# A decoder layer on eight cores: the sequence divided once at token 1152, with one program for each half

**Trace summary.** One profiled execution on the slowest core, in us unless ns is written; L12 is line 12 of the kernel. 1 busy time (PEld: TensorE's weight loads), 2 busy tenths in 40 slices (PEclk: granted clock), 3 DMA queues, 4 the chain that ended last, 5 costly groups with the idle time before them and its releaser, 6 DMA issues.

```text
span 1258.3 us, 21422 instructions; the slowest of 8 cores (1248.3 to 1258.3 us)
## 1 busy us (share of the span) xinstructions
PE 1171.3 (93%) x7900; PEld 645.8 (51%) x7900; DVE 578.1 (46%) x1270; ACT 378.4 (30%) x495; POOL 102.1 (8%) x196
## 2 busy tenths in 40 slices
PE   2798989999999999998999998999999999999996
PEld 1354544776444458765777544544444444444442
DVE  5573657434833322367554666633333333331443
ACT  3442444332011003555555555411111111111211
POOL 1010100110100110000000000110111011000000
PEclk9798889999999999999999999999999999999998
DMA  9947976663273364022020324264665586407543
GB/s 239 226 58 145 194 197 141 112 111 85 77 134 79 68 123 100 26 37 58 27 60 27 60 35 68 40 94 69 101 91 79 99 134 99 87 16 167 201 145 123
DMA packets 51365, 126.85 MB, mean 101 GB/s; under 512 B 5824, under 2 KB 12096, under 8 KB 48064
## 3 DMA queue, kind: packets, MB, share of 16 engines
q0 software_dynamic: 27648, 62.93, 33.1%
q1 hardware_dynamic: 23328, 62.44, 16.1%
q10 hardware_dynamic: 288, 0.11, 0.0%
HBM read 171.33 MB, written 17.04 MB: 150 GB/s over the span
## 4 chain that ended last, share of the span: by engine, by line
PE 81%; DVE 7%; DMA 5%; ACT 3%; issue 3%; DVEq 0%; SPq 0%; ACTq 0%
PE ps L1135 18%; PE ps L654 13%; PE ps L686 13%; PE ps L1184 9%; PE ps L522 5%; PE ps L803 5%; PE ps L1145 4%; PE ps L1139 4%; PE ps L774 3%; PE ps L891 3%; DMA zoz<-xt 2%; PE ps L568 2%; DVE zoz L847 1%; DMA r<-usc 1%; ACT uT L448 1%
## 5 line engine op out<-in xcount | busy, mean ns | idle before, releaser
L1135 PE MATMUL ps<-hTo,wring 128*128 128x512 bf16 x1024 | 226.2, 379 | 0.0
L172 POOL DMA_DIRECT2D wring<-wp x176 | 93.4, 548 | 946.8 <-PE ps L774 305.9
L522 PE MATMUL ps<-hTo,wring 128*128 128x384 bf16 x768 | 142.9, 351 | 21.7 <-DVE wring L529 14.0
L1135 PEld LDWEIGHTS ps<-hTo,wring 128*128 128x128 bf16 x1024 | 100.2, 98 | 120.5
L784 ACT ACTIVATE r<-ps 128x1024 bf16<-128x1024 f32 (+1 forms) x128 | 122.8, 968 | 89.7 <-PE ps L774 87.2
L1152 ACT ACTIVATE zoz<-zoz 128x512 f32<-128x512 f32 x64 | 40.2, 629 | 279.2 <-DVE zoz L1150 279.2
L654 PE MATMUL ps<-wring,hTo 128*128 128x256 bf16 x1024 | 122.3, 275 | 1.2 <-PE ps L774 1.2
L522 PEld LDWEIGHTS ps<-hTo,wring 128*128 128x128 bf16 x768 | 79.1, 105 | 84.0 <-issue 40.5
L803 PE MATMUL ps<-r 128*128 128x129 bf16 x1216 | 101.0, 220 | 17.8 <-DVE small L827 7.9
L686 PE MATMUL ps<-hTo,wring 128*128 128x512 bf16 x512 | 111.8, 379 | 0.0
L654 PEld LDWEIGHTS ps<-wring,hTo 128*128 128x128 bf16 x1024 | 97.1, 99 | 21.9 <-issue 10.6
(11 more groups left out here) (132 smaller groups left out, 1124.1 us busy)
## 6 DMA issues: line engine op xcount, KB each, us to landing
wring<-wp POOLq DMA_DIRECT2D x176, 256.0 KB, 7.8
r<-usc SPq DMA_DIRECT2D x32, 287.2 KB, 6.8
zoz<-xt SPq DMA_DIRECT2D x16, 512.0 KB, 6.4
hTx<-wop POOLq DMA_DIRECT2D x8, 1024.0 KB, 17.4
hTo<-xr SPq DMA_DIRECT2D x8, 1024.0 KB, 7.1
out<-hTo SPq DMA_DIRECT2D x16, 512.0 KB, 3.3
r<-xo SPq DMA_DIRECT2D x10, 768.0 KB, 8.0
ks<-r SPq DMA_DIRECT2D x32, 128.0 KB, 2.2
```

Source lines behind the costliest of these rows:

```text
L172: eng.dma_start(out=it[1][0], in_=it[1][1]).then_inc(self.dsem[it[2]], 16)
L522: t.op('pe', lambda e, dc=dc, x=x: e.matmul(bank(2 * par + x, 384), lhsT=w[:, dc, 128 * x:128 * x + 128], rhs=hTo[:, dc, 384 * g:384 * g + ...
L1135: t.op('pe', lambda e, dc=dc, k=k, w=w, o=o, cs=cs, tg=tg: e.matmul(o[k], lhsT=w[:, dc, cs], rhs=rhs512(dc, tg), start=(dc == 0), stop=(dc ...
```

**Timings so far.**

- median of 3 runs: 1261.04 us (1258.35 to 1328.14)
- profiled execution: 1259.89 us; span of its slowest core 1258.3 us
- spans of the 8 cores: 1248.3 to 1258.3 us
- TensorE matmul (PE) busy: 1171.3 us, 93%, 7900 matmuls
- VectorE (DVE) busy: 578.1 us, 46%
- ScalarE (ACT) busy: 378.4 us, 30%
- GpSimd (POOL) busy: 102.1 us, 8%
- DMA: 126.85 MB, mean 101 GB/s
- chain that ended last: PE 81%, DVE 7%, DMA 5%, ACT 3%, issue 3%

**Reference program.**

```
h = rms_norm(x);  q,k,v,z_a,u_glu,z_c,ga,gc = split(h @ w_in)     # 11264 columns
# attention: 8 heads, two softmax maps each (dim 64), causal, partial rotary on q and k
a = softmax(q1 k1) - lam * softmax(q2 k2);  o = a @ v             # value dim 128 per head
y_attn = (rms_norm(o) * (1 - lam_init) * silu(z_a)) @ w_o_attn
# convolution: 1024 channels, 31 taps, causal
u = glu(u_glu + b);  u = layer_norm(depthwise_conv(u));  u = silu(u) * silu(z_c)
y_conv = u @ w_pw2 + b_pw2
out = x + rms_norm((sigmoid(ga) * y_attn + sigmoid(gc) * y_conv) @ w_out)
```

**Modification.** The sequence is cut once. The core with half 0 owns tokens 0 to 1151 and needs no others: no halo (the first 32 columns of uT are zeroed), no hTx, K and V for 1152 tokens. The core with half 1 owns tokens 1152 to 2047, with one halo of 32, and loads and projects the 1152 earlier tokens for K and V. The block lists, group widths and buffers differ, so the kernel holds two complete programs; each engine loads a register from a one-element input and branches. Attention slots are pairs of 128-token tiles or one tile, with whole tiles of keys up to the diagonal; the masking bias is gone. Groups of moving columns are 384 wide on half 0, and 288, 320, 384 or 448 on half 1. The weight ring has four slots throughout (R1 and the GLU buffers that lay in the fourth have places of their own). Postponed VectorE operations of attention are taken 6 per step on half 0, 4 on half 1, as before.

```diff
+def emit(nc, half_d, progs):
...
+    def run(e, eng):
+        half = eng.value_load(half_d[0:1, 0:1])
+        with eng.If(half < 1):
+            progs[0].run(e, eng)
+        with eng.Else():
+            progs[1].run(e, eng)
...
-LAST = {0: 2, 1: 2, 2: 2, 12: 14, 13: 14}
-FSLOT = (1, 2, 0, 3)
+LAST = {0: 2, 1: 2, 2: 3, 12: 15, 13: 15}
...
+class Half:
+
+
+    def __init__(self, half):
+        self.half = half
+        if half == 0:
+            self.first, self.no, self.halo, self.nx = 0, 1152, 0, 0
+            self.xg = ((0, 384), (384, 384), (768, 384))
+            self.xtg = ()
+            self.fg = ((0, 384), (384, 384), (768, 384))
+            self.slots = ((0, 2), (2, 2), (4, 2), (6, 2), (8, 1))
+            self.rate = 6
+        else:
+            self.first, self.no, self.halo, self.nx = 1152, 896, 32, 1152
+            self.xg = ((0, 288), (288, 320), (608, 320))
+            self.xtg = ((0, 280), (280, 280), (560, 280), (840, 280))
+            self.fg = ((0, 448), (448, 448))
+            self.slots = ((0, 1), (1, 2), (3, 2), (5, 2))
+            self.rate = 4
...
+        self.kg = [(self.halo + c, n, self.first + c, True) for c, n in self.fg]
+        if self.nx:
+            self.kg += [(c, 384, c, False) for c in (0, 384, 768)]
+
+    def steps(self):
+
+        out = []
+        for si, (q0, nq) in enumerate(self.slots):
+            t0 = self.first // 128 + q0
+            lst = []
+            if nq == 2:
+                lst.append([(t0, 0, 256, 0, True), (t0 + 1, 128, 128, 256, True)])
+                lst += [[(k, 0, 256, 0, False), (k + 1, 0, 256, 256, False)] for k in range(0, t0, 2)]
+            else:
+                r = t0 % 4
+                ent = [(t0 - r + i, 0, 128, 128 * i, False) for i in range(r)] + [(t0, 0, 128, 128 * r, True)]
+                lst.append(ent)
+                lst += [[(k + i, 0, 128, 128 * i, False) for i in range(4)] for k in range(0, t0 - r, 4)]
...
-                for tg in range(2):
+            for tg, (c0, n) in enumerate(H.fg):
...
+    for i in range(2, NT):
...
-        for i in range(2, 8):
```

More of the change, by code:

```diff
@@ L155, in check, with run, _ @@
                     e, ptr[e], len(self.prog[e]), self.prog[e][ptr[e]][:3]))
[L157 to L193, removed]
+    def run(self, e, eng):
+        sem = self.sem[e]
+        for it in self.prog[e]:
+            if it[0] == 'wait':
+                k = it[1]
+                eng.wait_ge(self.sem[k] if k in self.sem else self.dsem[k], it[2])
+            elif it[0] == 'op':
+                ins = it[1](eng)
+                if it[2]:
+                    ins.then_inc(sem, 1)
+            else:
+                eng.dma_start(out=it[1][0], in_=it[1][1]).then_inc(self.dsem[it[2]], 16)
+def emit(nc, half_d, progs):
+    for t in progs:
+        t.check()
+    def run(e, eng):
[4 more added lines that the diff above has]
+            progs[1].run(e, eng)
+    with nc.Block() as block:
+        @block.tensor
+        def _(eng):
+            run('pe', eng)
+        @block.scalar
+        def _(eng):
+            run('act', eng)
+        @block.vector
+        def _(eng):
+            run('dve', eng)
+        @block.gpsimd
+        def _(eng):
+            run('pool', eng)
+        @block.sync
+        def _(eng):
+            run('sp', eng)
 def panel_cols():
@@ L234, in build @@
[L234 to L237, removed]
+    half_d = dram("half", [1, 1], I32)
+    io = {"xf": dram("xf", [S * D], F32),
+          "xr": dram("xr", [1152, D], F32),
+          "wp": dram("wp", [44, 128, 4096], F32),
+          "wop": dram("wop", [8, 128, 4096], F32),
+          "wout": dram("wout", [8, 128, 4096], F32),
+          "cf": dram("cf", [128, CF_N], F32),
+          "cw": dram("cw", [128, CW_N], F32),
+          "cb": dram("cb", [128, CB_N], BF16),
+          "cst": dram("cst", [5, 128, 896], F32),
+          "wvec": dram("wvec", [128, D], F32),
+          "out": dram("out", [1152, D], F32, kind="ExternalOutput"),
+          "usc": dram("usc", [8, 128, 1184], BF16, kind="Internal"),
+          "ks": dram("ks", [8, 128, S], BF16, kind="Internal"),
+          "qs": dram("qs", [8, 128, 1152], BF16, kind="Internal")}
@@ L290, in build @@
[L290 to L331, removed]
-        accs = [f32v(r1, 43264 + 2080 * k, 516).rearrange("p (b c n) -> p b c n", b=2, c=2) for k in range(2)]
@@ L364, in build @@
-        loaded = set()
-        def load_upto(k):
-            for n in range(k + 1):
-                if n < P_F and n not in loaded:
-                    loaded.add(n)
-                    load_panel(n, n % 3)
-        def panel(k):
-            load_upto(LAST.get(k, k + 2))
-            slot = k % 3
-            return (wring[:, 4096 * slot:4096 * (slot + 1)].rearrange("p (a n) -> p a n", a=16),
-                    [('W', slot, c) for c in range(4)])
-        t.dma('act', cfs[:, 0:CF_A], cf_d[:, 0:CF_A], writes=['cf'], key='cf')
@@ L476, in spread @@
-        def spread(i, b, off):
-            t.op('pe', lambda e: e.matmul(bank(b, 128, off), lhsT=onesf, rhs=dg[i % 3], start=True, stop=True),
-                 reads=['onesf', ('dg', i % 3)], writes=[('ps', b)])
-        def own_sums(g):
-            sum_cols([So[:, 384 * g + 128 * i:384 * g + 128 * i + 128] for i in range(3)], [('So', g)])
-            rsqrt(rgrp[:, g, :], bank(6, 3), 3, 1024.0 / D, 1e-6, [('ps', 6)], [('rgrp', g)])
-            for i in range(3):
-                diag(rgrp[:, g, i:i + 1], ('rgrp', g), i)
@@ L792, in emit_pv @@
-        def emit_pv(n):
-            h, s, kind, x, first, last = pairs[n]
-            slot, hl = (h // 2) % 2, h % 2
-            u = x if kind == 'own' else 4 + x
-            diag = kind == 'own' and x == s
-            et = ET[n % 3]
-            todo = [(k, sub) for k in range(2) for sub in range(2) if not (diag and k == 1 and sub == 0)]
-            for k, sub in todo:
-                o = 256 if diag and k == 1 else 256 * k + 128 * sub
-                for c in range(2):
-                    end = last and c == 1 and (k == 1 or (1, sub) not in todo)
-                    t.op('pe', lambda e, k=k, sub=sub, c=c, o=o, end=end: e.matmul(
-                        bank(4 + sub, 129, 256 * c), lhsT=et[:, c, o:o + 128], rhs=VA[slot][:, 2 * u + k, hl, 0:129],
-                        start=(first and k == 0 and c == 0), stop=end),
-                        reads=[('ET', n % 3), ('VA', slot, u), ('Vone', slot)], writes=[('ps', 4 + sub)],
-                        sig=((k, sub) == todo[-1] and c == 1) or end)
-            if last:
-                finalize(h, s)
@@ L907, in wait_for @@
-        def wait_for(e, names):
-            t._deps(e, names, [])
-        def wait_most(e, slot):
-            wait_for(e, [('W', slot, 2)])
-        def own_run(i):
-            own_half(i)
-            own_sq(i)
-            if i % 4:
-                own_sum(i - 1)
-            if i % 4 == 3:
-                own_sum(i)
-        for i in range(4):
-            x_load(i)
-        wait_for('pool', [('xs', 1)])
-        load_upto(0)
-        wait_for('sp', [('W', 0, 1)])
-        for i in range(4, 8):
-            x_load(i)
@@ new lines, in build, with __init__, bf, f32 @@
+        sem = {k: es.enter_context(nc.semaphore("s_" + k)) for k in Trk.ENG}
+        dsem = {}
+        progs = []
+        for half in range(2):
+            with ExitStack() as mem:
+                t = Trk(nc, es, sem, dsem)
+                program(nc, t, Half(half), io, ps, mem)
+                progs.append(t)
+        emit(nc, half_d, progs)
+    return nc
+class Bump:
+    def __init__(self, base, at=0):
+        self.base, self.at = base, at
+    def bf(self, n):
+        v = self.base[:, self.at // 2:self.at // 2 + n]
+        self.at += 2 * n
+        return v
+    def f32(self, n):
+        v = self.base[:, self.at // 2:self.at // 2 + 2 * n].bitcast(F32)
+        self.at += 4 * n
+        return v
+    def skip(self, n):
+        self.at += n
+        return self
@@ L1228, in build @@
[L1228 to L1239 removed]
+    glu_mm(0, 1)
@@ new lines, in program @@
+    own_sums(1)
+    glu_mm(1, 0)
+    own_factors(1)
+    glu_ev(0, 1)
+    glu_mm(1, 1)
+    glu_ev(1, 0)
+    glu_mm(2, 0)
+    glu_ev(1, 1)
+    own_run(8)
+    glu_mm(2, 1)
+    own_run(9)
+    glu_ev(2, 0)
+    own_run(10)
+    own_run(11)
+    glu_ev(2, 1)
+    t.handover([('xs', k) for k in range(7)], all_s1 + all_s2 + [('yT', cc, g) for cc in range(8) for g in range(NG)])
+    t.handover([('xsq', k) for k in range(2)], [('wdg', 0), ('wdg', 1), 'ysq'] + [('dgx', k) for k in range(9)])
+    glu_mm(0, 2)
@@ new lines, in program, with oth_run, next_conv @@
+    own_sums(2)
+    glu_mm(1, 2)
+    own_factors(2)
+    glu_ev(0, 2)
+    shift_load(0)
+    wd_build(0)
+    glu_mm(2, 2)
+    glu_ev(1, 2)
+    own_cols()
+    if NX:
+        halo_copy()
+    nx = [0]
+    NP = 4 * len(H.xtg)
+    def oth_run():
+        if nx[0] > 0:
+            oth_sum(nx[0] - 1)
+            if nx[0] + 2 < NP:
+                xt_load(nx[0] + 2)
```

(208 more changed lines are left out.)

1541 lines of the change are left out of this document (735 added, 806 removed).

**Predicted.** TensorE, busy 1171 of 1258 us, was taken as the bound; matmul counts gave -86 us (first half) and -78 us (second), about 1175 and 1183 us. With 5 to 15 us allowed, it predicted 1192 us, range 1174 to 1218.

**Effect.** Change in run time: -3.9%.

The kernel is faster: the ratio to the kernel before is 0.9611, 95% interval 0.958 to 0.9642. The median is 1211.03 us (1209.35 to 1262.95, 4 runs); against 1261 us that is about 49 us (1261 x 0.0389). The interval rests on undisturbed executions of both kernels alone; each kernel also had some about 5% longer, in which one die's clock was lower.

A forecast was written before the change was run, and what follows sets the result against it.

The forecast's parts named there:

- less TensorE work: Whole kernel: matmuls counted by core at old durations, first half 86 us less, second half 78 us less.
- K and Q stage: Stage before attention: 42 us less on the first half, 7 us less on the second.
- Probability-times-V matmuls: Attention: from 1216 to 720 on the first half (-41 us), to 1456 on the second (+20 us).
- the price on the first half: First half's own-token stages with 1152 tokens for 1024: gates and projections 42 us more, output and tail 14 us more.
- the size of the first half's attention: First half's attention: shrinks from 309 us to about 210 us.
- VectorE's 179 us of work there: First half's attention: VectorE's work hardly falls, with 40 slot ends in place of 32.
- GLU: GLU matmuls, 143 us: unchanged on the first half (1152 columns), 28 us less on the second (928 columns).
- the allowance: Whole kernel: 5 to 15 us for the other tokens' stream, VectorE in the first half's attention, and the branch.
- the stream of the other half's tokens: Second half's GLU loop: shorter loop must hide the transfers, one formerly 12 us on the chain of waits; within the allowance.
- register load and branch: Start of the kernel: costs a few microseconds, within the allowance.
- the strongest way to the other side: First half: VectorE limits attention, 40 us of waiting returns, own-token work 12% dearer; about 1240 us; no separate chance given.
- the slow fetch of code: Part of the about 1240 us case: the branch into the far program fetches its code slowly throughout; no separate size.

**Why the prediction was right in its direction and wrong in its size.**

The prediction was 1192 us, 69 us less than before; the kernel took 1211 us, 49 us less, which lies inside the stated range of 1174 to 1218 us.

**The main cause of the gain is less TensorE work, as forecast.** The first half no longer projects K and V of 896 tokens that its queries never see: its K and Q stage went from 166 to 125 us, TensorE busy without a gap in both, and the first quarter of V from 28 to 15.7 us. Probability-times-V matmuls fell from 1216 to 720 there. On the second half, the smaller share of own tokens took 41 us from the gates and 14 us from the output. K and Q, the first V, and the second half's gates and output came within a few microseconds of what the counts times the durations of the old profile gave; the price on the first half (gates and output 64 us dearer, 56 forecast) was somewhat higher. On the first half, which sets the time, all stages but GLU together gave 26 us, where 89 us were forecast; the other 25 us of its 51 came from GLU, where a loss of 4 us was forecast. That half of its gain was luck.

**The step that failed is the size of the first half's attention.** I had put it at 210 us, from 309 us, and allowed 5 to 15 us in all for waits. It took 267 us. I had named VectorE's 179 us of work there, which I said hardly falls, and had treated it as a small risk, because 179 of 210 us still looked as if it fitted. It doesn't: the work rose to 193 us, VectorE was busy 72% of the 267 us, and it set the pace. Shown by runs: with the postponed normalisation left out on the first half, the stretch took 218 us at a granted clock of 1.00; with 23 us of VectorE's work (the copies of finished sums out of PSUM at slot ends) moved to ScalarE it took 246 us; with 21 us given back, as another operation done twice, 265 us again. So about 49 of the 56 us that were missing are VectorE's, and 7 us (218 against 211) were missing without it. Those lie in how I took work off TensorE: I had subtracted groups of matmuls by their busy time. In the attention of the kernel before (core 1, 493 to 802 us) these groups add up to 333 us, where TensorE was busy 288 us, since they overlap:

```profile
L803 PE MATMUL ps<-r 128*128 128x129 bf16 x1214 | 100.8, 220 | 17.6 <-DVE small L827 7.9 <-DVE r L826 3.1 <-DVE small L401 1.6
L891 PE MATMUL ps<-hTo,wring 128*128 128x512 bf16 x256 | 66.6, 384 | 1.2 <-PE ps L774 1.1
L774 PE MATMUL ps<-r 64*128 64x256 bf16 (+1 forms) x640 | 61.0, 270 | 0.9 <-ACT r L784 0.8
L654 PE MATMUL ps<-wring,hTx 128*128 128x256 bf16 x384 | 50.2, 274 | 0.5 <-PE ps L774 0.5
L654 PE MATMUL ps<-wring,hTo 128*128 128x256 bf16 x384 | 50.0, 273 | 1.2 <-PE ps L774 1.2
L874 PE MATMUL ps<-cbs,zoz 128*128 128x128 bf16 x48 | 4.0, 229 | 0.0
```

With the normalisation left out, the sum of the groups had fallen by 97 us (333 to 235), about as forecast, but TensorE's busy time only by 84 us (288 to 203); 7 us less idle time made up for half of the difference.

**Why 72% is full.** This part is read from the trace of the first half's attention and was not tried. VectorE takes its operations in order, and was idle for 75 of 267 us. The mask waits for the exponential (14.3 us in all), an operation on z_conv for ScalarE's tanh (17.7 us), and many of its 714 operations are short, with gaps between them (7.0 us before the 70 that combine the two maps alone, of which the profile puts 0.5 us down to the operation before):

```profile
L955 DVE SCALAR_TENSOR_TENSOR r<-r,small 128x128 f32<-128x128 f32 x70 | 24.5, 351 | 7.0 <-DVE r L952 0.5
L909 DVE TENSOR_TENSOR r<-r,cbs 128x256 bf16<-128x256 bf16 x72 | 20.9, 290 | 17.8 <-ACT r L904 14.3
L1027 DVE SCALAR_TENSOR_TENSOR r<-r 128x384 f32<-128x384 f32 x23 | 12.8, 559 | 17.7 <-ACT r L1026 17.7
```

The Trainium skill, in "TensorE: Matmul & The Clock Gate" under "Architectural detail", says that VectorE's queue is strictly first in, first out; the trace agrees: a copy that TensorE was waiting for started 2.85 us after the first of the postponed operations queued ahead of it, and TensorE stood still for 4.00 us. The Trainium skill, in "Perfetto Trace Analysis" under "Identifying the Most-Contended Engine", takes the engine of highest occupancy for the most contended, but judges TensorE by its share of peak work and by its weight loads, not by its matmul busy time. As far as weight loads go, the trace agrees: they were busy 53% (140 of 267 us) and ScalarE 42%, against VectorE's 72%. By matmul busy time, 81% (218 of 267 us), TensorE would have looked like the limit, and I had planned by that. How the 28% divides between round trips and gaps is open.

**The clock is a consequence.** TensorE's granted clock in this stretch was 0.94, down to the level of 1.2 GHz after it had stood still for 4.00 us. With VectorE relieved of the normalisation it was 1.00. The lower clock adds to the loss, but doesn't start it: nearly the same matmuls kept TensorE busy 218 us at 0.94 and 203 us at 1.00, which is 15 of the 49 us, and the other 34 us are idle time.

**Which operations go first mattered little, as far as it was tried.** I first took TensorE's waits for the copies at slot ends to come from bunched postponed operations: slots of 1 and 2 steps follow one another at a head's start. Taking the slots in another order left the waits at 25.6 us (26.0 before) and the stretch at 269 us, and four postponed operations per step in place of six gave 273 us. Four buffers for the copies in place of two gave 269 us, but left the order of VectorE's operations as it was, so that run shows nothing of order. Where VectorE was full, a wait taken away at one place came back at another. An order that lets VectorE's masks and its operations on z_conv go ahead of all postponed work was not tried.

**GLU was mis-sized both ways, probably by one cause.** I scaled GLU by its columns: no change on the first half, 28 us less on the second. It became 25 us shorter on the first half and, with the convolution, 15 us in place of 32 us shorter on the second. What I had put into the allowance was a large term: the stream of the other half's tokens, with its loads and its VectorE and ScalarE work, held up the GLU loop. The second half still has it; with the stream left out there z_attn began at 182.8 us in place of 209.8 us, and TensorE was busy 73.5 of the loop's 74 us. The first half has lost it: its loop is busy 89.6 of 90 us at a clock of 0.98, where the kernel before had 98.8 of 112 us at 0.90. TensorE's waits for the VectorE operation that reads a finished GLU group out of PSUM go the same way; they are given for the kernel before, the first half, the second half, and the second half without the stream:

```profile
PE ps L522 <- DVE wring L529: 14.0, 5, 6.0
PE ps L648 <- DVE r L658: 2.8, 2, 1.4
PE ps L648 <- DVE r L658: 18.8, 6, 5.7
PE ps L648 <- DVE r L658: 3.0, 3, 1.3
```

That the stream's absence is the cause on the first half as well is read from the traces, and wasn't run by itself; its halos are gone too. Nor was it tried which part of the stream counts, its loads or its work on VectorE and ScalarE.

**The branch costs little.** I had put a few microseconds for the register load and branch at the start. The first load is issued at 2.52 us in place of 1.07 us, and the first scaling begins at 7.85 us in place of 6.77 us. The Trainium skill, in "Runtime: NRT & Kernel Launch" under "Instruction fetch mechanics", warns that a taken branch to far code stalls the fetch of instructions; the trace shows 1.1 to 1.5 us at the start, for register load and branch together, and none in the 124.5 us of K and Q, which are busy to the end.

**Where the time ended.** Without allowance I had 1175 us for the first half and 1183 us for the second; they took 1208 and 1200 us. Of the strongest way to the other side, VectorE as the limit with 40 us of waiting, the waiting did come, with 49 us. It was paid for in part by GLU, which on the first half ended 29 us earlier than forecast, and the slow fetch of code that I had coupled to it didn't appear, so the kernel still became 3.9% faster. With GLU as I had forecast it, the first half would by my estimate have ended at about 1237 us (1208 and 29), about 2% under the time before.

**What to carry to other kernels.**

Before work is taken off the engine that bounds a stretch, set the other engines' work against the new length of that stretch, with their round trips: here VectorE, in order and with short operations that wait on others, was full at 72% busy. Move a dose of its work elsewhere and then give the dose back in another form; that tells the amount of work from the place of the operations that were moved. Before a run is made to test an order, check that its edit changes the order. And a stream that runs beside a loop belongs to the loop's cost: scale it with its own size, not with the loop's columns.

**What the runs showed of the hardware that was unexpected.**

VectorE paced the first half's attention at 72% busy, and taking 23 us of work from it shortened that stretch by 22 us, while ScalarE had been busy 42% (112 of 267 us). Two complete programs behind one branch cost 1.1 to 1.5 us at the start of 1208 us, and nothing was seen of it later.
